# GpSimd masks A, X is taken from transposes of T, and the weights stream in 512 KB pieces

**Profile.** One profiled execution on the slowest core, in us unless ns is written; L12 is line 12 of the kernel. 1 busy time (PEld: TensorE's weight loads), 2 busy tenths in 40 slices (PEclk: granted clock), 3 DMA queues, 4 the chain that ended last, 5 costly groups with the idle time before them and its releaser, 6 DMA issues.

```text
span 1335.6 us, 16766 instructions; the slowest of 8 cores (1320.4 to 1335.6 us)
## 1 busy us (share of the span) xinstructions
PE 1133.4 (85%) x6686; PEld 970.2 (73%) x6686; DVE 1028.8 (77%) x1270; ACT 643.1 (48%) x905; POOL 77.8 (6%) x120
## 2 busy tenths in 40 slices
PE   0522999999999977988988989989986999999995
PEld 0322789999999956977877878868775777777774
DVE  3578658899987958677777877868877888888883
ACT  0401755544443456125144134147666776767662
POOL 0000000132211111000000000000000000000000
PEclk9955999998998997999999999999998999999997
DMA  9999486999999799144143242159995999999992
GB/s 292 338 316 339 150 278 214 278 301 311 303 302 289 251 295 304 33 158 162 70 154 128 95 175 76 66 190 313 333 314 190 314 345 336 337 337 338 338 339 84
DMA packets 47325, 326.83 MB, mean 245 GB/s; under 512 B 5632, under 2 KB 5632, under 8 KB 9744
## 3 DMA queue, kind: packets, MB, share of 16 engines
q1 hardware_dynamic: 42192, 306.59, 68.8%
q0 software_dynamic: 5056, 19.17, 4.7%
HBM read 320.50 MB, written 5.24 MB: 244 GB/s over the span
## 4 chain that ended last, share of the span: by engine, by line
PE 37%; DVE 26%; DMA 24%; ACT 8%; issue 4%; SPq 0%; POOL 0%; DVEq 0%; ACTq 0%; POOLq 0%
DMA raw<-in_wstream_dram 14%; DVE w_lo L860 11%; PE bank L1291 8%; PE bank L1292 8%; PE bank L1293 8%; DVE ada_acc L838 6%; DMA raw<-in_adastream_dram 5%; ACT w_hi L476 5%; DMA raw<-in_mostream_dram 5%; PE bank L1572 3%; PE bank L1576 2%; PE bank L1322 2%; PE bank L1566 1%; DVE conv L994 1%; DVE ada_acc L852 1%
## 5 line engine op out<-in xcount | busy, mean ns | idle before, releaser
L476 ACT ACTIVATE w_hi<-raw 128x1024 fp32r<-128x1024 f32 x408 | 412.8, 1053 | 371.0 <-DMA raw<-in_wstream_dram 262.5
L860 DVE TENSOR_TENSOR w_lo<-raw,w_hi 128x1024 fp32r<-128x1024 f32 x408 | 485.5, 1228 | 120.5 <-ACT w_hi L476 119.0
L1291 PE MATMUL bank<-w_hi,h_hi 128*128 128x512 f32 x416 | 180.4, 434 | 32.4 <-DVE w_lo L860 23.2
L838 DVE SCALAR_TENSOR_TENSOR ada_acc<-raw,csilu,ada_acc 128x2048 f32<-128x2048 f32 x75 | 176.1, 2348 | 31.7 <-DMA raw<-in_adastream_dram 29.5
L1291 PE MATMUL bank<-act_hi,w_hi 128*128 128x264 f32 (+1 forms) x640 | 186.5, 291 | 1.8 <-DVE w_lo L860 1.8
L1293 PE MATMUL bank<-act_lo,w_hi 128*128 128x264 f32 (+1 forms) x640 | 182.8, 286 | 0.0
L1292 PE MATMUL bank<-act_hi,w_lo 128*128 128x264 f32 (+1 forms) x640 | 182.6, 285 | 0.0
L1292 PE MATMUL bank<-w_hi,h_lo 128*128 128x512 f32 x416 | 169.1, 407 | 0.0
L1293 PE MATMUL bank<-w_lo,h_hi 128*128 128x512 f32 x416 | 168.9, 406 | 0.0
L1291 PEld LDWEIGHTS bank<-w_hi,h_hi 128*128 128x128 f32 x416 | 81.3, 195 | 67.2 <-DVE w_lo L860 31.5
L1291 PEld LDWEIGHTS bank<-act_hi,w_hi 128*128 128x128 f32 x640 | 123.9, 194 | 3.0 <-issue 1.9
(11 more groups left out here) (292 smaller groups left out, 1722.1 us busy)
## 6 DMA issues: line engine op xcount, KB each, us to landing
raw<-in_wstream_dram SPq DMA_DIRECT2D x172, 1024.0 KB, 8.5
raw<-in_adastream_dram SPq DMA_DIRECT2D x80, 1024.0 KB, 9.4
raw<-in_mostream_dram SPq DMA_DIRECT2D x32, 1024.0 KB, 8.7
raw<-in_adalast_dram SPq DMA_DIRECT2D x8, 1024.0 KB, 4.9
xs<-in_xT_dram POOLq DMA_DIRECT2D x1, 4224.0 KB, 44.7
dn_d<-conv POOLq DMA_DIRECT2D x16, 256.0 KB, 7.4
dm_raw<-in_unit_masks_dram POOLq DMA_DIRECT2D x1, 2560.0 KB, 17.2
k_in<-dn_d POOLq DMA_DIRECT2D x8, 256.0 KB, 4.8
```

What stands on the lines that cost most here:

```text
L476: act.activation(w_hi[q % 4][:, :], raw[pos % 4][:, half * PIECE:(half + 1) * PIECE], ACT.Copy).then_inc(hi_done, 1)
L838: dve.scalar_tensor_tensor(out=acc[:, :], in0=src[:, :], scalar=csilu[:, m:m + 1], in1=acc[:, :], op0=ALU.mult, op1=ALU.add).then_inc(ada_ ...
L860: dve.tensor_tensor(w_lo[q % 4][:, :], raw[POS_W[w] % 4][:, half * PIECE:(half + 1) * PIECE], w_hi[q % 4][:, :].bitcast(FP32), ALU.subtrac ...
L1291: pe.matmul(out, a_hi, b_hi, start=first, stop=False)
```

**Old kernel.**

- median of 3 runs: 1345.73 us (1342.4 to 1347.42)
- span of the profiled execution: 1335.6 us, slowest of 8 cores (1320.4 to 1335.6)
- busy: PE 85%, DVE 77%, ACT 48%, POOL 6%
- moved by DMA: 326.83 MB, mean 245 GB/s
- rate in the 40 slices, first three: 292, 338, 316 GB/s
- rate in the slices of the pairs (17 to 26): 66 to 175 GB/s
- rate in the last slices but one: 336 to 339 GB/s
- chain that ended last, by engine: PE 37%, DVE 26%, DMA 24%, ACT 8%, issue 4%

**Reference program.**

```python
def hybrid_layer(x, c, w_ada, b_ada, ...):
    mod = jnp.dot(jax.nn.silu(c), w_ada) + b_ada
    shift1, scale1, gate1, shift2, scale2, gate2 = jnp.split(mod[:, None, :], 6, axis=-1)
    h = rms_norm(x, norm1_w) * (1.0 + scale1) + shift1
    proj = jnp.dot(h, w_in)
    qkv_dn, z_dn, beta_dn, a_dn, q_sw, kv_sw, gates = split_last(proj, IN_SIZES)
    y_dn = deltanet_branch(qkv_dn, z_dn, beta_dn, a_dn, ...)
    y_sw = window_gqa_branch(q_sw, kv_sw, q_norm_w, k_norm_w, sink)
    gate_dn, gate_sw = jnp.split(jax.nn.sigmoid(gates), 2, axis=-1)
    merged = gate_dn * jnp.dot(y_dn, w_dn_proj) + gate_sw * jnp.dot(y_sw, w_swa_proj)
    x = x + gate1 * jnp.dot(merged, w_out)
    h = rms_norm(x, norm2_w) * (1.0 + scale2) + shift2
    u = jnp.square(jax.nn.relu(jnp.dot(h, w_mlp_in)))
    return x + gate2 * jnp.dot(u, w_mlp_out)

def gated_delta_chunked(q, k, v, g, beta):
    ...
    a_kk = jnp.where(strict, jnp.einsum('bhncd,bhnsd->bhncs', k_beta, k) * decay, 0.0)
    t_inv = lax.linalg.triangular_solve(eye + a_kk, jnp.broadcast_to(eye, a_kk.shape),
                                        left_side=True, lower=True, unit_diagonal=True)
    u = jnp.einsum('bhncs,bhnse->bhnce', t_inv, v_beta)
    w = jnp.einsum('bhncs,bhnsd->bhncd', t_inv, k_beta * jnp.exp(g)[..., None])
    ...
```

**Patch.**

- GpSimd multiplies A by the mask of each level (`joins`) into `a_lvl0` and `a_lvl1`, which alternate, and Y = masked A x X comes out masked; ScalarE copies Y.
- At levels 1 to 5 only T is updated by a product and a subtraction. X is the transpose of the new T, made by TensorE and copied by ScalarE. At level 6 only X is updated.
- The masks of the two directions are added up into one, so that all ten matrices use one mask a level, in fp32; before they were one per unit, in bf16.
- The ring has eight buffers of 512 KB, and each transfer fills one. At the start a piece holds 512 columns of two rows of tiles, afterwards 1024 columns of one.
- The modulation's 176 pieces go: 64 at the start, 10 around the attention projections and before the pairs, 54 in the q, k, v projection, 12 in each pair. It is summed over partitions in smaller chunks.

```diff
...
+HIGHS_AT = {"first": 6, "front": 6, **{f"lvl{lvl}": 6 + lvl for lvl in range(1, LEVELS)}, "s0v": 14, "s1r": 16, "s2r": 17, "ends": 18, "oks": 19, "own": 20}
...
-ADA_PAIR = 2
-ADA_AFTER = tuple(W_GATE + ROWS_PAIR // 4 * p + n for p in range(HEADS // 2) for n in (2, 3))
+ADA_FIRST = 4 * KT
+N_ADA_PIECES = 2 * N_ADA
+FIRST_CHUNKS = 8
+CHUNKS = FIRST_CHUNKS + (N_ADA_PIECES - ADA_FIRST) // KT
+ADA_PAIR = {5: 2, 6: 2, 7: 2, 8: 2, 9: 2, 12: 1, 14: 1}
+
+
+def ada_after(q):
+
+    if q == 2 * W_SWQ - 1:
+        return 6
+    if q == 2 * W_GATE + 3:
+        return 4
+    if 2 * W_DN <= q < 2 * W_Z:
+        tile, half = divmod(q - 2 * W_DN, 2)
+        return 2 if half == 0 and tile % 3 == 0 and 0 < tile < 19 else 1
+    if 2 * W_GATE + 4 <= q < 2 * W_MERGE:
+        return ADA_PAIR.get((q - 2 * W_GATE) % 16, 0)
+    return 0
 
 
 def stream_plan():
 
-    plan = [("ada", n) for n in range(2 * KT)] + [("w", 0), ("w", 1)]
-    ada = 2 * KT
...
-        elif W_DN <= w < W_Z:
-            many = 2 if w % 3 != (W_DN + 2) % 3 or w < W_DN + 12 else 1
-        elif w in ADA_AFTER:
-            many = 1
-        for _ in range(many):
+    plan = [("ada", n) for n in range(ADA_FIRST)] + [("w", q) for q in range(4)]
+    ada = ADA_FIRST
+    for q in range(4, 2 * N_W):
+        plan.append(("w", q))
+        for _ in range(ada_after(q)):
             plan.append(("ada", ada))
             ada += 1
-    assert ada == N_ADA
+    assert ada == N_ADA_PIECES
     return plan
+
...
-    raw = [r(f"raw{b}", [P, SLOT]) for b in range(4)]
+    raw = [r(f"raw{b}", [P, PIECE]) for b in range(RING)]
...
+    joins = r("joins", [P, LEVELS, P])
...
-                before, j = PLAN[n - 4]
+            if n >= RING:
+                before, j = PLAN[n - RING]
                 if before == "w":
-                    sp.wait_ge(lo_done, 2 * j + 2)
+                    sp.wait_ge(lo_done, j + 1)
                 else:
-                    sp.wait_ge(ada_step, j + 1)
+                    sp.wait_ge(ada_step, ada_steps(j))
+            dst = raw[n % RING]
...
+            for lvl in range(1, LEVELS):
+                for b in range(3):
+                    if lvl == 1:
+                        pool.wait_ge(a_made, 3 * p + b + 1)
+                    if 6 * p + lvl > 2:
+                        pool.wait_ge(y_mm, at_level(p, lvl - 2, b))
+                    pool.tensor_tensor(a_lvl[lvl % 2][b][:, :, :], amat[b][:, :, :], joins[:, lvl, :].unsqueeze(1).to_broadcast([P, batch_n[b], P]), ALU.mult).then_inc(a_masked, 1)
...
+            def copy_x(lvl, b):
+
+                act.wait_ge(x_turned, at_level(p, lvl + 1, b))
                 act.activation(Xm[b][:, :, :], bank[X_BANK[b]][:, 0:batch_n[b] * P].rearrange("p (c n) -> p c n", n=P), ACT.Copy).then_inc(x_copied, 1)
-            gates_to(rows_by(p, "front"))
+
+            def copy_y(lvl, b):
+
+                act.wait_ge(y_mm, at_level(p, lvl, b))
+                act.activation(Ym[b][:, :, :], bank[Y_BANK[b]][:, 0:batch_n[b] * P].rearrange("p (c n) -> p c n", n=P), ACT.Copy).then_inc(ym_copied, 1)
+
+            copy_x(0, 0)
+            copy_x(0, 1)
+            gates_to(p, HIGHS_AT["front"])
             for lvl in range(1, LEVELS):
-                gates_to(rows_by(p, f"lvl{lvl}"))
+                copy_y(lvl, 0)
+                copy_y(lvl, 1)
+                if lvl == 1:
+                    copy_x(0, 2)
+                gates_to(p, HIGHS_AT[f"lvl{lvl}"])
+                copy_y(lvl, 2)
+                if lvl < LEVELS - 1:
+                    copy_x(lvl, 0)
+                    copy_x(lvl, 1)
+                if lvl == 4:
+                    gate_values(2 * p)
+                if lvl < LEVELS - 1:
+                    copy_x(lvl, 2)
 
             for s in range(3):
                 for j in range(2):
                     act.wait_ge(vn_mm[j], 3 * p + s + 1)
                     act.activation(vdec[:, j, :], bank[1 + j][:, P:2 * P], ACT.Copy, scale=kd_u[:, 2 + s, 2 * p + j:2 * p + j + 1]).then_inc(v_copied[j], 1)
                 if s:
...
-            elif m == 0:
-                dve.tensor_scalar(acc[:, :], src[:, :], csilu[:, 0:1], None, ALU.mult).then_inc(ada_step, 1)
+        def ada(a):
+
+            pos, c = POS_ADA[a], ada_chunk(a)
...
-            if t:
-                last.then_inc(ada_step, 1)
+                n, parts, m = PIECE, 1, (a - ADA_FIRST) % KT
+                acc = ada_acc[c % 2][:, :]
+                free = c - 1
+            for t in range(parts):
+                src = raw[pos % RING][:, t * n:(t + 1) * n]
+                col = csilu[:, m + t:m + t + 1]
+                if m + t == 0:
+                    if free > 0:
+                        dve.wait_ge(ada_summed, free)
+                    dve.tensor_scalar(acc, src, col, None, ALU.mult).then_inc(ada_step, 1)
+                else:
+                    dve.wait_ge(ada_step, KT * c + m + t)
+                    dve.scalar_tensor_tensor(out=acc, in0=src, scalar=col, in1=acc, op0=ALU.mult, op1=ALU.add).then_inc(ada_step, 1)
 
         def split_lo_piece(q):
 
...
+        dve.tensor_tensor(joins[:, :, :], dm_raw[:, 0, M_LVL:, :], dm_raw[:, 1, M_LVL:, :], ALU.add).then_inc(dm_cast, 1)
...
+        next_adas()
+
+
+        def update_t(p, lvl, b):
 
             n = batch_n[b]
-            bx, bt = bank[X_BANK[b]], bank[Y_BANK[b]]
-            dve.wait_ge(xp_mm[b], 6 * p + lvl)
+            dve.wait_ge(tp_mm, at_update(p, lvl, b))
             if lvl == 1:
-                dve.wait_ge(x_copied, 3 * p + b + 1)
+                dve.wait_ge(t_made, 3 * p + b + 1)
             else:
-                dve.wait_ge(x_upd[b], 6 * p + lvl - 1)
-            dve.tensor_tensor(Xm[b][:, :, :], Xm[b][:, :, :], bx[:, 0:n * P].rearrange("p (u n) -> p u n", n=P), ALU.subtract).then_inc(x_upd[b], 1)
-            if lvl < LEVELS - 1:
-                dve.wait_ge(tp_mm[b], 5 * p + lvl)
-                if lvl == 1:
-                    dve.wait_ge(t_made, 3 * p + b + 1)
-                else:
-                    dve.wait_ge(t_upd[b], 5 * p + lvl - 1)
-                dve.tensor_tensor(Tm[b][:, :, :], Tm[b][:, :, :], bt[:, 0:n * P].rearrange("p (u n) -> p u n", n=P), ALU.subtract).then_inc(t_upd[b], 1)
-
-        low_piece = [2 * (W_GATE + 2)]
+                dve.wait_ge(t_upd, at_update(p, lvl - 1, b))
+            dve.tensor_tensor(Tm[b][:, :, :], Tm[b][:, :, :], bank[Y_BANK[b]][:, 0:n * P].rearrange("p (u n) -> p u n", n=P), ALU.subtract).then_inc(t_upd, 1)
+
+        def update_x(p, b):
+
+            n = batch_n[b]
+            dve.wait_ge(xp_mm, 3 * p + b + 1)
+            dve.tensor_tensor(Xm[b][:, :, :], Xm[b][:, :, :], bank[X_BANK[b]][:, 0:n * P].rearrange("p (u n) -> p u n", n=P), ALU.subtract).then_inc(x_upd, 1)
...
-            dve.tensor_tensor(batch_view(flat(Tm[b]), b), batch_view(flat(amat[b]), b), level_mask(b, 0), ALU.mult).then_inc(t_first, 1)
+            dve.tensor_tensor(Tm[b][:, :, :], amat[b][:, :, :], joins[:, 0, :].unsqueeze(1).to_broadcast([P, batch_n[b], P]), ALU.mult).then_inc(t_first, 1)
...
             first_inverse(p, 2)
 
             for lvl in range(1, LEVELS):
+                if lvl == 1:
+                    lows_to(p, "front")
                 for b in range(3):
-                    dve.wait_ge(y_mm[b], 6 * p + lvl)
-                    dve.tensor_tensor(batch_view(flat(Ym[b]), b), batch_view(bank[Y_BANK[b]], b), level_mask(b, lvl), ALU.mult).then_inc(y_masked[b], 1)
-                    if lvl == 1 and b == 0:
-                        lows_to(p, "front")
-                    if b:
-                        update(p, lvl, b - 1)
-                update(p, lvl, 2)
-                if p == 0 and lvl == 4:
-                    ada_finish(4)
+                    if lvl < LEVELS - 1:
+                        update_t(p, lvl, b)
+                    else:
+                        update_x(p, b)
                 lows_to(p, f"lvl{lvl}")
-                if 2 <= lvl < 2 + 2 * ADA_PAIR:
-                    ada_half(5 * KT + ADA_PAIR * p + (lvl - 2) // 2, lvl % 2)
+                if lvl < LEVELS - 1:
+                    next_adas()
...
-
-                pe.wait_ge(t_made, 3 * p + b + 1)
+            def turn_t(lvl, b):
+
+                if lvl == 0:
+                    pe.wait_ge(t_made, 3 * p + b + 1)
+                else:
+                    pe.wait_ge(t_upd, at_update(p, lvl, b))
                 for i in range(batch_n[b]):
                     last = pe.transpose(part(bank[X_BANK[b]], i), Tm[b][:, i, :], ident[:, :])
                 last.then_inc(x_turned, 1)
...
+            turn_t(0, 1)
 
             pe.wait_ge(decays, 4 * p + 2)
 
             def level_y(lvl, b):
-                if lvl == 1:
-                    pe.wait_ge(x_copied, 3 * p + b + 1)
-                else:
-                    pe.wait_ge(x_upd[b], 6 * p + lvl - 1)
-                    pe.wait_ge(t_upd[b], 5 * p + lvl - 1)
+                pe.wait_ge(a_masked, at_level(p, lvl, b))
```

(121 more changed lines are left out.)

195 lines of the change are left out of this document (77 added, 118 removed).

**Estimate beforehand.** Pairs were taken as a TensorE-VectorE chain, the projection as bound by TensorE, the last 400 us by DMA. 1345.7 - 24 (pairs) - 6 (projection) = about 1315 us, between 1290 and 1346; faster by over 0.5% 0.76.

**Effect.** New time over old: 1.0269, so slower.

The changed kernel took 1381.35 us (median of 4 runs, 1378.98 to 1382.77) against 1344.07 us for the kernel before (4 runs beside it): ratio 1.0269, with an interval of 1.0249 to 1.029. The slowest core's span went from 1335.6 to 1377.2 us, 41.6 us more.

A forecast was written before the change was run, and what follows sets the result against it.

The forecast's parts named there:

- The step that failed: q, k, v projection: loses 15 MB of modulation and 15 x 2.35 us of VectorE; TensorE sets the pace, so 6 us saved.
- The 19 us: Projection, read as 300 to 550 us: TensorE idle time, busy 231 of 250 us, out of which 6 us were to come.
- The start and the end: Both stages, bound by DMA, were to keep their time, since smaller pieces move as many bytes.
- its sentence on the other side: Slower case, about 1372 us: 1 us more in each of 24 levels, 2% lost in 400 us of streaming; slower 0.12.
- the last 400 us: End of the kernel: said to run at 336 to 339 GB/s and to be bound by DMA.
- The pairs: Four pairs of heads, a chain between TensorE and VectorE: 6 us saved a pair, 24 us in all.
- GpSimd's masks: 18 masks a pair: 5 us estimated for a level's 1280 columns, off the chain, within a level of about 8 us.
- the forecast of 9.5 us: VectorE's net work less in a pair: loses 19.7 us of masks and X updates, gains 10.2 us of modulation steps.

**Why the prediction was wrong.**

The prediction was 1315 us, faster by 29 us; the kernel took 1381 us, slower by 37 us. Stages are compared on the slowest core of each profile, where the span grew by 41.6 us.

**The main cause.** In the changed kernel three sums of the modulation over partitions stand in the q, k, v projection behind tiles 2, 9 and 16, the first that a rule on the order of the stream allows. There TensorE, which sets the pace of this stage, waits: 16.6 us behind tile 2 for ScalarE's copy of the decay sums, and 5.6 and 2.9 us behind tiles 9 and 16 for VectorE's last modulation step. At each it then issues 16 small sums and comes back to the weights' products at 1.2 GHz. With the three sums and what belongs to them two tiles later the kernel was slower than the kernel before by a ratio of 1.0056 instead of 1.0269, and the projection took 245.9 us instead of 275.1 us. With the first alone moved the ratio was 1.017. One such wait, put into the kernel before without any work, cost 12.1 us.

**The step that failed** is the projection: "TensorE sets its pace there: 6 us, out of 19 us that PE idles". It was to get 6 us shorter, since 15 MB and 35 us of VectorE leave it, and it got 25.6 us longer. A wait of TensorE was put at nothing. Whether TensorE stays fed hangs on where the in-order program puts the sums, which the change had moved from two fixed tiles to a rule that picks the first possible one.

The 19 us were also read in the wrong place. They are the idle time from 300 to 550 us, but the projection ends at 472 us, and in the kernel before TensorE idled 0.0 us up to there and 18.7 us behind it:

```profile
300.00:472.00 172.00, 172.00 (x1377) 170.15 (x1375) 150.70 (x164) 75.35 (x125) 33.71 (x52) 0.96 0.92 293
472.00:550.00 78.00, 59.29 (x298) 49.51 (x297) 56.87 (x84) 44.00 (x67) 11.06 (x18) 0.85 0.77 247
```

With the sums late the projection took 239.6 to 247.1 us on the different cores, against 244.8 to 249.7 us in the kernel before. The middle of these is 8 us apart, near the 6 us forecast, but that nearness is luck: TensorE's idle time stayed as it was (3.7 us before, 3.4 us with the sums late), and the gain lay in its busy time, with 48 small sums in the stage instead of 64 and a clock of up to 0.99 instead of 0.97. A stage bound by TensorE has no room for a wait of TensorE.

**The start and the end** were said to stay, as "smaller pieces move as many bytes". The start was 10.3 us longer, the merge with the output projection 4.6 us and the MLP 7.2 us. Transfers halved to rows of 2 KB in the start alone, in the kernel before, cost 8.6 us (321 to 305 GB/s up to 132.7 us); transfers halved to rows of 4 KB from there on cost 20.1 us (338 to 327 GB/s in the MLP). The changed kernel lost less in the MLP than that run, 7.2 us against 10.0 us, and has twice as many buffers; that these help is argued, not shown. The prediction had this price, as 2% of 400 us, but only in its sentence on the other side, and left it out of the sum. It was too small as well: 8 us, where these three stages lost 22 us. And the last 400 us were said to run at 336 to 339 GB/s: of their twelve slices in the profile of the kernel before, six do, some 200 us.

**The pairs** were forecast to save 6 us each, 24 us in all, and saved 11.9 us. The levels did better than forecast: from the first to the last product Y they took 51.8 us before and 44.2 us after (means of the last three pairs). But as a whole these pairs went only from 95.1 to 93.0 us each (the first pair saved 5.7 us), as most of the gain went back outside the levels. The recursion after them, between its first and last product, took 5.0 to 5.4 us before and 6.3 to 8.8 us after. TensorE's granted clock in it was 1.00 in all three pairs before and 0.67, 0.80 and 0.74 after; why it fell there was not tested. The step from the levels to the recursion took 9.0 us before and 10.4 us after. And VectorE shed 2.7 us of work in the pair from 706.7 to 803 us (742.4 to 836 us after), not 9.5 us.

**GpSimd's masks** were taken to be off the chain and free. Off the chain they are: a mask took 1.4 to 1.6 us in the mean, the three of a level 4.3 us, and no wait of TensorE for one shows in the pairs. Free they are not. VectorE's groups in that pair, first before, then after (the modulation took 1279 ns a step before):

```profile
L1117 DVE TENSOR_TENSOR Tm<-ident,Tm 128x384 f32<-128x384 f32 x2 | 1.1, 559 | 0.1
```

```profile
L920 DVE SCALAR_TENSOR_TENSOR ada_acc<-raw,csilu,ada_acc 128x1024 f32<-128x1024 f32 x11 | 16.6, 1511 | 0.5
L1132 DVE TENSOR_TENSOR Tm<-Tm,bank 128x384 f32<-128x384 f32 x10 | 5.5, 554 | 5.0 <-PE bank L1617 4.6
L1166 DVE TENSOR_TENSOR Tm<-ident,Tm 128x384 f32<-128x384 f32 x2 | 2.5, 1242 | 0.1
L1166 DVE TENSOR_TENSOR Tm<-ident,Tm 128x512 f32<-128x512 f32 x1 | 1.6, 1649 | 0.0
```

Steps of the same shape got longer: the modulation from 1279 to 1511 ns, the first T from 559 to 1242 ns, while the update of T, with one operand in PSUM, kept its 554 ns. Over a pair that is 11 x 0.23 us for the modulation, 2 x 0.68 + 0.96 us for the first T (its step of 512 columns took 693 ns before) and 16 x 0.07 us for `w_lo` (1219 to 1285 ns), together 6.0 us, and 6.8 us is what lay between the forecast of 9.5 us and the 2.7 us measured. The longer steps are those beside a mask: in the changed kernel one `w_lo` step at 764.17 us, in the middle of seven masks, took 2.28 us, and those clear of masks 1.22 us.

**What stays open.** The stretch between the start and the projection is 4.0 us longer, and the runs explain at most 1 us of it. That the late sums leave the kernel 0.6% slower and not faster fits the sum of the rest: the transfers' stages lost 22 us and the stretch before the projection 4.0 us, against 11.9 us gained in the pairs and some 8 us in the projection. But no run had late sums and whole rows together.

**What to carry to other kernels.**

In a program whose engines run in order, a short instruction that waits for the slowest of three engines costs most of that wait on the engine that sets the pace (12.1 us of a wait of 15.2 us here), and then a slow clock (1.2 GHz for some 4 us behind the first wait): when work is moved, look for who waits where, before counting what it is worth. Place a sum some steps after its last input, not at the first moment that is allowed. When idle time is read from a window, cut the window where the stage ends. In a stage bound by DMA, halving a transfer isn't free because the bytes are the same; take the price from the stage's rate, and put it into the sum.

**What the runs showed of the hardware.**

- VectorE instructions got longer beside GpSimd's masks when both of their inputs lay in SBUF: 1242 ns instead of 559 ns. One with an input in PSUM took 554 ns with and without a mask beside it. The Trainium skill, "SBUF — State Buffer", section "Who interferes with whom", says that a VectorE instruction with two SBUF inputs contends with a GpSimd instruction that reads SBUF, and that one with at most one SBUF input does not, outside VectorE's 2-port modes. The trace agrees on both.
- With DMA at a share of 0.97 to 1.00 the rate was 338 GB/s with rows of 8 KB in 1 MB transfers, 327 and 321 GB/s with 4 KB in 512 KB transfers, and 305 GB/s with 2 KB in 512 KB transfers in the start, where 8 KB in 1 MB gave 321 GB/s. Length of row and size of transfer changed together in all of these.
- A stop of 16.6 us of TensorE in a stretch of dense products, with 16 one-column sums behind it, was followed by some 4 us of products at 0.22 us instead of 0.12 us from start to start (granted clock 0.50 instead of 1.00). 32 one-column sums in 4.7 us without any stop were followed by the same, until 314 us in the kernel before.
